# Rings of six slots instead of eight, one half of the query weights loaded once, and four rows gathered ahead of the last score

## The chip, the cores and the metric

One core of one Trainium2 chip runs the whole program in one launch. The metric is the device time of one execution in microseconds (us); the time before is the median of three runs.

## The reference, cut to what matters

Two transformer blocks run one after the other over 16 meta tokens and 256 real tokens of width 1024, all in fp32. The first block mixes tokens (stick-breaking attention and gated linear attention) and then has a product-key expert layer; the second block has windowed attention, a linear recurrence and a feed-forward layer. The change touches the expert layer. For each of the 256 real tokens, 8 heads pick 16 experts each out of 16384, so 128 experts per token, and each expert is one row of 1024 numbers in a table U and one in a table V:

```python
q = (t @ w_peer_q).reshape(T, PEER_HEADS, 2, PEER_HALF)
s1 = jnp.einsum('thd,hkd->thk', q[:, :, 0], sub_keys1)
s2 = jnp.einsum('thd,hkd->thk', q[:, :, 1], sub_keys2)
...
act = jax.nn.gelu(jnp.einsum('nkd,nd->nk', expert_u[e], xt), approximate=False)
return jnp.einsum('nk,nkd->nd', g * act, expert_v[e])
```

`e` are the picked experts and `g` their softmax gates.

## The kernel before

**Tiles and units.** The 256 tokens are two tiles of 128, one token per partition. A unit is one head of one tile, so there are 16 units, and a unit has 16 rows: row r stands for the k-th pick of each of the 128 tokens (r = 16 u + k, 0 to 255). For each row, GpSimd (POOL) issues two indirect DMAs of 128 table rows of 4 KB each, one from U (L522) and one from V (L528). In this document U(r) and V(r) are the two gathers of row r. VectorE (DVE) then forms the dot product of U(r) with the token (`dot`, L1327), ScalarE (ACT) takes its gelu, weighs it by the gate and writes it on a diagonal (`row_weight`, L772 to L777), and TensorE (PE) multiplies this diagonal with V(r), two 512-column halves of two passes each, so four matmul records a row (L1908), summing the rows of a tile in PSUM.

**The rings.** U(r) lands in slot r mod 8 of the U ring and V(r) in slot r mod 8 of the V ring. U(r) may be issued when the dot of row r-8 is done (`dot_ready`), V(r) when the products of row r-8 are done (`row_used`). POOL issues U(0), V(0), U(1), V(1) and so on in this fixed order, and a wait of one holds all behind it.

**Where the rings lie.** Six blocks `wblk0` to `wblk5` of 2048 KB each hold the weights of each stage in turn; the rings are laid over blocks that the stage no longer needs. Before the change the U ring is `wblk0` and `wblk1`, and the V ring `wblk4` and `wblk5`, four slots in each. Until the last score of the first tile, these blocks hold the query weights (`wblk0` and `wblk4`), the keys and queries (`wblk1`), and the mixed and normalised activations of tile 0 (`mixT_of[0]`, `hn2T_of[0]`, in `wblk5`). So POOL waits for all eight scores of tile 0 (`score_ready`, written by ACT at L717) before U(0). It also waits for the picks of unit u (`uidx_ready`, the end of the routing on DVE, L1317).

**Query weights.** `queries` (L1820) multiplies tile t with `w_peer_q`, whose two halves of 512 columns are loaded for each tile anew: for tile 0 before the gathers, for tile 1 in the midst of them (L426), into `wblk2` and `wblk3`.

**What is woven in.** Row by row, the rest of tile 1's token mixing is woven between the rows of tile 0 (`second_mixing`, on PE, ACT and DVE), then tile 1's queries and scores, and after row 158 the first projections of the second block. The SP queue issues the plain loads, each behind the semaphore that frees its block.

**Order.** Everything is written out by hand: each engine runs its own instruction list in order, and only semaphores order the engines against each other.

Of the kernel before, what the change touches and what calls it, by code (L numbers as in the profile page):

```python
# [12 lines left out]
P = 128  # L13
D = 1024
KD = D // P
# [11 lines left out]
NSUB = P // SUB  # L27

HEADS, NKEYS, TOPK = 8, 128, 16
RING = 8  # L30
UNITS = REAL * HEADS
ALL_ROWS = UNITS * TOPK
TILE_ROWS = HEADS * TOPK
# [18 lines left out]
W_COLS = 512  # L52
# [90 lines left out]
def two_blocks_kernel(nc, x, meta1, meta2, cols, rows, w_in, w_gate, w_out, w_peer_q, keys, expert_u,  # L143
# [7 lines left out]
    with ExitStack() as ctx:  # L151
# [41 lines left out]
        def at(kb, shape, dt=F32):  # L193

            n = 1
            for s in shape:
                n *= s
            a = (area_r if dt is R32 else area)[:, int(kb * 256):int(kb * 256) + n]
            if dt is U32:
                a = a.bitcast(dt)  # L200
            if len(shape) == 1:
                return a
            names = "abcd"[:len(shape)]
            return a.rearrange(f"p ({' '.join(names)}) -> p {' '.join(names)}",
                               **{k: s for k, s in zip(names[1:], shape[1:])})

        def blk(i, shape, dt=F32):

            names = "abcd"[:len(shape)]
            return (wblk_r if dt is R32 else wblk)[i][:, :].rearrange(f"p ({' '.join(names)}) -> p {' '.join(names)}",  # L210
                                           **{k: s for k, s in zip(names[1:], shape[1:])})
# [31 lines left out]
        def late(b, n, shape):  # L243

            names = "abcd"[:len(shape)]
            size = shape[0] * (shape[1] if len(shape) > 1 else 1)
            v = wblk[b][:, 1024 * n:1024 * n + size]
            if len(shape) == 1:
                return v
            return v.rearrange(f"p ({' '.join(names)}) -> p {' '.join(names)}",  # L250
                               **{k: s for k, s in zip(names[1:], shape[1:])})

        mixn_of = [at(8, [D]), at(42, [D])]
        sq_of = [at(4, [2, 512]), at(59, [2, 512])]
        mixT_of = [late(5, 2, [KD, P]), at(63, [KD, P])]
        hn2T_of = [late(5, 3, [KD, P]), at(12, [KD, P])]
        qpT_of = [late(1, 0, [HEADS, P]), at(24.5, [HEADS, P])]
        keyT_of = [late(1, 1, [HEADS, NKEYS]), at(42, [HEADS, NKEYS])]
        hn2_of = [at(54, [D]), at(30, [D])]
# [24 lines left out]
        iota16 = small2[:, 192:208]  # L284
        gla_ss = small2[:, 0:8].rearrange("p (t a) -> p t a", t=2)
        gla_rr = small2[:, 8:16].rearrange("p (t a) -> p t a", t=2)
        uring = [blk((0, 1)[s // 4], [4, D])[:, s % 4, :] for s in range(RING)]
        vring = [blk((4, 5)[s // 4], [4, D])[:, s % 4, :] for s in range(RING)]


        hM2 = at(0, [D])
# [99 lines left out]
        @block.sync  # L391
        def _(sp_q):
            def block_of(src, c0):
                return src.rearrange("(k p) n -> p k n", p=P)[:, :, c0:c0 + W_COLS]

            sp_q.dma_start(h[:, 0, :], x[0:P, :]).then_inc(S("h_loaded0"), 16)
            sp_q.dma_start(h[:, 1, :], x[P:SEQ, :]).then_inc(S("h_loaded1"), 16)
            sp_q.dma_start(hM[0:META, :], meta1).then_inc(S("h_loaded2"), 16)
            sp_q.dma_start(col[:, :], cols).then_inc(S("col_loaded"), 16)
            for q, i in enumerate(W_IN_ORDER):  # L400
                if q == W_HELD:
                    sp_q.dma_start(row[:, :], rows.partition_broadcast(P)).then_inc(S("row_loaded"), 16)
                if q >= W_HELD:

                    sp_q.wait_ge(S("proj_made"), STEP_END[q - W_HELD])
                sp_q.dma_start(blk(q % W_HELD, [KD, W_COLS]), block_of(w_in, i * W_COLS)).then_inc(S(f"w_in_loaded{q}"), 16)
                if q == 0:
                    sp_q.dma_start(wlast[:, :, :], w_in.rearrange("(k p) n -> p k n", p=P)[:, :, 6 * W_COLS:])\
                        .then_inc(S("narrow_loaded"), 16)
                    sp_q.dma_start(wgate[:, :], w_gate).then_inc(S("narrow_loaded"), 16)  # L410


            sp_q.wait_ge(S("proj_made"), STEP_END[2])
            sp_q.dma_start(blk(2, [KD, W_COLS]), block_of(w_out, 0)).then_inc(S("w_out_loaded0"), 16)
            sp_q.wait_ge(S("proj_made"), STEP_END[3])
            sp_q.dma_start(blk(3, [KD, W_COLS]), block_of(w_out, W_COLS)).then_inc(S("w_out_loaded1"), 16)
            sp_q.wait_ge(S("proj_made"), STEP_END[4])
            sp_q.dma_start(blk(0, [KD, W_COLS]), block_of(w_peer_q, 0)).then_inc(S("w_pq_loaded"), 16)
            sp_q.dma_start(blk(4, [KD, W_COLS]), block_of(w_peer_q, W_COLS)).then_inc(S("w_pq_loaded"), 16)
            sp_q.wait_ge(S("proj_made"), len(PJ))  # L420
            sp_q.dma_start(keyT_of[0], keys).then_inc(S("keys_loaded"), 16)


            sp_q.wait_ge(S("mix_made"), 2)
            for i in range(2):
                sp_q.dma_start(blk(2 + i, [KD, W_COLS]), block_of(w_peer_q, i * W_COLS)).then_inc(S("w_pq_loaded"), 16)  # L426
            sp_q.dma_start(keyT_of[1], keys).then_inc(S("keys_loaded"), 16)
            sp_q.wait_ge(S("score_ready"), UNITS)
            sp_q.dma_start(hM2[0:META, :], meta2).then_inc(S("h2_loaded"), 16)
            for i in range(2):  # L430
                sp_q.dma_start(blk(2 + i, [KD, W_COLS]), block_of(w_in2, i * W_COLS)).then_inc(S("w_in2_loaded"), 16)
            sp_q.wait_ge(S("dot_ready"), TILE_ROWS)
            sp_q.dma_start(wtail[:, :, :], w_in2.rearrange("(k p) n -> p k n", p=P)[:, :, 1024:1792])\
                .then_inc(S("w_in2_loaded"), 16)

            sp_q.wait_ge(S("dot_ready"), ALL_ROWS)
            sp_q.dma_start(blk(1, [KD, W_COLS]), block_of(w_out2, W_COLS)).then_inc(S("w_out2_loaded"), 16)
            sp_q.dma_start(blk(0, [KD, W_COLS]), block_of(w_out2, 0)).then_inc(S("w_out2_loaded"), 16)

            w1v = w_ff1.rearrange("(k p) n -> p k n", p=P)  # L440
            w2v = w_ff2.rearrange("(g c p) n -> p g c n", p=P, c=FF_GROUP)

            def load_ff1(g, s):
                sp_q.dma_start(blk(FF_AT[s], [KD, W_COLS]), w1v[:, :, bass.ds(g * W_COLS, W_COLS)])\
                    .then_inc(S(f"w_ff1_loaded{s}"), 16)

            def load_ff2(g, s):
                sp_q.dma_start(blk(FF_AT[s] + 1, [FF_GROUP, D]), w2v[:, bass.ds(g, 1), :, :].rearrange("p g c n -> p (g c) n"))\
                    .then_inc(S(f"w_ff2_loaded{s}"), 16)

            sp_q.wait_ge(S("row_used"), ALL_ROWS)
            load_ff1(0, 0)
            sp_q.wait_ge(S("proj2_made"), len(PJ2))
            load_ff1(1, 1)
            load_ff2(1, 1)
            sp_q.wait_ge(S("o2_made"), 4)
            load_ff2(0, 0)
            with sp_q.Fori(1, FF_PAIRS) as i:
                for s in range(2):

                    sp_q.wait_ge(S("f1_made"), (i * 2 + s - 1) * FF_GROUP)
                    load_ff1(i * 2 + s, s)
                for s in range(2):

                    sp_q.wait_ge(S("f2_group"), i * 2 + s - 1)
                    load_ff2(i * 2 + s, s)
            for t in range(REAL):
                sp_q.wait_ge(S("out_ready"), t + 1)
                sp_q.dma_start(out[t * P:(t + 1) * P, :], h[:, t, :]).then_inc(S("out_stored"), 16)
            sp_q.wait_ge(S("out_stored"), 16 * REAL)  # L470
# [3 lines left out]
        def _(pool):  # L474
# [55 lines left out]
                    in_offset=bass.IndirectOffsetOnAxis(ap=uidx[:, u % 3, k:k + 1], axis=0),  # L530
                ).then_inc(S(f"v_row{r % RING}"), 16)

            pool.wait_ge(S("score_ready"), HEADS)
            for u in range(UNITS):
                pool.wait_ge(S("uidx_ready"), u + 1)
                for k in range(TOPK):
                    gather(u, k)


# [1071 lines left out]
        def _(pe):  # L1611
# [9 lines left out]
            for j in range(6):  # L1621
                t, n = j // 2, ROWS[j // 2]
# [189 lines left out]
            def queries(t, c, ks=range(KD)):  # L1812
                if c == 0 and 0 in ks:
                    pe.wait_ge(S("hn2T_ready"), 2 * t + 2)
                    pe.wait_ge(S("w_pq_loaded"), 32 * t + 32)
                if c >= 2:
                    pe.wait_ge(S("qpT_ready"), t * HEADS + c - 1)
                b = (0, 4)[c // 4] if t == 0 else 2 + c // 4
                for k in ks:
                    ins = nc.tensor.matmul(ps(c % 2)[:, 0:P], w_slice(b, (c % 4) * P, P)[:, k, :], hn2T_of[t][:, k, :],  # L1820
                                           start=(k == 0), stop=(k == KD - 1))
                if KD - 1 in ks:
                    ins.then_inc(S("pq_made"), 1)
# [282 lines left out]
```

## Time and profile before

| | |
|---|---|
| Median of three runs | 1222.47 us (1219.06 to 1224.85) |
| Profiled execution, its own time | 1221.3 us |
| Span of its trace | 1219.6 us |
| Mean granted TensorE clock | 0.943 |
| DMA, whole span | 345.77 MB, 283 GB/s read and written |
| First gather issued, last gather issued | 213.9 us, 899.8 us |

The profiled execution is one execution with a trace. Its own time is 1.7 us longer than the span from the first to the last instruction. The times in the views count from the start of that span. In the views, "idle before <-X" says how long an engine stood still before an instruction and what ended that; "issue" there means that no semaphore was waited for. An SPq line is an instruction of the SP queue, and "to landing" is the time from the start of a DMA's issue to the arrival of its data.

### The profile page before, as it was taken

The numbers are of one execution on the slowest core, as the hardware profiler recorded it, in microseconds if no ns is written. First come the engines' busy times: TensorE is split into PE (matmuls) and PEld (weight loads), VectorE is DVE, ScalarE is ACT, GpSimd is POOL, SyncE is SP. The second block draws the span as 40 slices with busy tenths as digits, with TensorE's granted clock in tenths as the row PEclk, the third lists the DMA queues.
The fourth block names the chain that finished last, engine by engine and source line by source line (L and its number), as shares of the span: only waits on it lengthen the run. The fifth ranks groups of instructions, "written<-read, shape, count | busy, mean of one in ns | idle before, by whom it ended". The sixth has DMA issues, their size and how long they took to land.

```text
span 1219.6 us, 12981 instructions
## 1 busy us (share of the span) xinstructions
PE 1044.0 (86%) x4248; PEld 642.1 (53%) x4248; DVE 692.4 (57%) x1558; ACT 542.9 (45%) x1333; POOL 503.1 (41%) x555
## 2 busy tenths in 40 slices
PE   4989998799988967997667788898986887999996
PEld 4777757344433322552223244443536745998995
DVE  6342224687786655477457766665444654744743
ACT  5333333588554433354246434445332722634542
POOL 1000100777777776777457777776750000000000
PEclk9988798799999998999899999999998987999999
DMA  9421400999999999999999999999985310455420
GB/s 354 173 82 39 168 18 1 349 409 410 408 407 409 409 405 406 409 409 401 403 408 410 409 409 409 409 409 409 406 314 207 138 37 34 150 195 207 175 102 34
DMA packets 106430, 345.77 MB, mean 284 GB/s; under 512 B 10128, under 2 KB 10144, under 8 KB 106240
## 3 DMA queue, kind: packets, MB, share of 16 engines
q0 software_dynamic: 73856, 268.73, 55.5%
q1 hardware_dynamic: 32512, 76.27, 17.1%
q8 instruction: 32, 0.52, 0.2%
q14 instruction: 30, 0.25, 0.1%
HBM read 343.92 MB, written 1.05 MB: 283 GB/s over the span
## 4 chain that ended last, share of the span: by engine, by line
PE 46%; DMA 24%; POOL 11%; ACT 6%; DVE 6%; issue 5%; SPq 0%; DVEq 0%; POOLq 0%
DMA wblk<-in_expert_u,small 23%; PE banks L1668 12%; PE banks L1908 10%; PE banks L1653 8%; PE banks L2043 8%; POOL wblk L528 6%; POOL wblk L522 5%; PE banks L2000 2%; PE banks L1820 2%; DVE wblk L1327 2%; PE banks L1897 1%; PE banks L1803 1%; DMA wblk<-in_w_in 1%; ACT area L777 1%; ACT L772 1%
## 5 line engine op out<-in xcount | busy, mean ns | idle before, releaser
L1908 PE MATMUL banks<-wblk,area 128*128 128x512 f32 x1024 | 510.8, 629 | 108.3 <-ACT area L777 96.4
L1327 DVE SCALAR_TENSOR_TENSOR wblk<-wblk,banks 128x1024 f32<-128x1024 f32 x256 | 312.3, 1220 | 237.7 <-DMA wblk<-in_expert_u,small 237.2
L1908 PEld LDWEIGHTS banks<-wblk,area 128*128 128x128 f32 x1024 | 182.0, 194 | 352.1 <-ACT area L777 194.2
L528 POOL DMA_INDIRECT wblk<-in_expert_v,small x256 | 244.3, 954 | 122.4 <-PE banks L1908 67.3
L522 POOL DMA_INDIRECT wblk<-in_expert_u,small x256 | 241.4, 943 | 121.9 <-issue 70.5
L772 ACT ACTIVATE small<-small 128x1 f32<-128x1 f32 x256 | 51.6, 201 | 327.1 <-DVE wblk L1327 326.5
L777 ACT ACTIVATE area<-ident,small 128x128 f32<-128x128 f32 x256 | 102.9, 402 | 10.4 <-PE banks L1908 2.1
L2043 PE MATMUL banks<-area_r 128*128 128x256 f32 x512 | 95.0, 288 | 2.2 <-DVE area_r L1558 2.2
L1668 PE MATMUL banks<-wblk_r,area_r 128*128 128x512 f32 x384 | 87.8, 389 | 0.0
L2043 PEld LDWEIGHTS banks<-area_r 128*128 128x128 f32 x512 | 82.3, 197 | 2.8 <-DVE area_r L1558 2.6
L1668 PEld LDWEIGHTS banks<-wblk_r,area_r 128*128 128x128 f32 x384 | 71.8, 188 | 14.7
L773 ACT ACTIVATE small<-small 128x1 f32<-128x1 f32 x256 | 75.4, 295 | 8.3
L2043 PE MATMUL banks<-area_r,wblk_r 128*128 128x256 f32 x256 | 73.6, 288 | 0.0
L1668 PE MATMUL banks<-area 64*128 64x128 f32 (+10 forms) x328 | 56.8, 326 | 5.1 <-DVE area L1091 2.6
L1668 PEld LDWEIGHTS banks<-area 64*128 64x128 f32 (+2 forms) x328 | 43.6, 208 | 31.0 <-issue 23.4
L498 POOL TENSOR_SCALAR_AFFINE_SELECT area<-area 128x128 f32<-128x128 f32 x16 | 6.8, 427 | 125.3 <-DVE area L1072 101.8
L1653 PE MATMUL banks<-area_r,wblk_r 128*128 128x256 f32 (+1 forms) x288 | 48.0, 339 | 7.4 <-DVE area_r L1019 4.6
L1653 PEld LDWEIGHTS banks<-area_r,wblk_r 128*128 128x128 f32 x288 | 46.4, 242 | 8.8 <-DVE area_r L1019 4.7
L961 ACT ACTIVATE area<-banks 128x256 f32<-128x256 f32 x32 | 12.3, 384 | 86.9 <-PE banks L2043 86.9
L2043 PEld LDWEIGHTS banks<-area_r,wblk_r 128*128 128x128 f32 x256 | 50.4, 197 | 0.0
L1653 PE MATMUL banks<-wblk_r,area_r 128*128 128x512 f32 (+1 forms) x192 | 48.0, 412 | 0.0
L1593 DVE TENSOR_TENSOR area<-area 128x256 f32<-128x256 f32 x32 | 13.6, 426 | 55.6 <-ACT area L961 55.6
(290 smaller groups left out, 1220.6 us busy)
## 6 DMA issues: line engine op xcount, KB each, us to landing
wblk<-in_w_ff SPq DMA_DIRECT2D x16, 2048.0 KB, 8.3
wblk<-in_w_in SPq DMA_DIRECT2D x8, 2048.0 KB, 12.6
wblk<-in_w_out SPq DMA_DIRECT2D x4, 2048.0 KB, 8.2
wblk<-in_w_peer_q SPq DMA_DIRECT2D x4, 2048.0 KB, 16.4
wblk<-in_expert_u,small POOLq DMA_INDIRECT x256, 15.7
wblk<-in_expert_v,small POOLq DMA_INDIRECT x256, 15.6
area<-in_w_in SPq DMA_DIRECT2D x1, 3072.0 KB, 51.6
row<-in_rows SPq DMA_DIRECT2D x1, 2564.0 KB, 20.4
```

Of the source, the lines that this page charges most:

```text
L522: nc.gpsimd.indirect_dma_start(out=uring[r % RING], out_offset=None, in_=expert_u, in_offset=bass.IndirectOffsetOnAxis(ap=uidx[:, u % 3, k ...
L528: nc.gpsimd.indirect_dma_start(out=vring[r % RING], out_offset=None, in_=expert_v, in_offset=bass.IndirectOffsetOnAxis(ap=uidx[:, u % 3, k ...
L772: link(nc.scalar.activation(ggel[:, p, k:k + 1], dots[:, p, k:k + 1], ACT.Gelu))
L773: link(nc.scalar.activation(gw[:, p, k:k + 1], ggel[:, p, k:k + 1], ACT.Copy, scale=gate[:, u % 3, k:k + 1]))
L777: nc.scalar.activation(diag_of[u // HEADS][:, r % DIAGS, :], ident[:, :], ACT.Copy, scale=gw[:, p, k:k + 1])\
L1327: nc.vector.scalar_tensor_tensor(out=uring[r % RING], in0=uring[r % RING], scalar=1.0, in1=dot_banks(u // HEADS)[:, :], op0=ALU.mult, op1= ...
L1653: ins = nc.tensor.matmul(out_, w, x_, start=(k == 0 and i == 0), stop=(k == KD - 1 and i == 2))
L1668: return nc.tensor.matmul(o, a, b, start=start, stop=stop, skip_group_check=True)
L1820: ins = nc.tensor.matmul(ps(c % 2)[:, 0:P], w_slice(b, (c % 4) * P, P)[:, k, :], hn2T_of[t][:, k, :], start=(k == 0), stop=(k == KD - 1))
L1908: ins = nc.tensor.matmul(pairs[t][:, 512 * half:512 * half + 512], diag_of[t][:, r % DIAGS, :], vring[r % RING][:, 512 * half:512 * half + ...
L2000: ins = nc.tensor.matmul(banks2[t][:, 512 * i:512 * i + 512], mixT2[:, k, t * P:t * P + P], w_slice(i, 0, W_COLS)[:, k, :], start=(k == 0) ...
L2043: ins = nc.tensor.matmul(ps(c)[:, 0:SEQ], w[:, k, :], x_[:, k, :], start=(k == 0 and n == 0), stop=(k == KD - 1 and n == 2))
```

## The change

The rings get six slots each. The U ring's slots 0 to 3 stay in `wblk0` and its slots 4 and 5 are the first two quarters of `wblk1`; the V ring's slots 0 to 3 stay in `wblk4` and its slots 4 and 5 are the other two quarters of `wblk1`. So `wblk5` is free of rings: it takes the second half of the query weights, which stays there for both tiles. The activations `mixT_of[0]` and `hn2T_of[0]` move from `wblk5` to `wblk1`. For tile 0 the second half is loaded after the last projection instead of right after the first half. For tile 1 only the first half is loaded. POOL waits for the first four queries of tile 0 (those that read `wblk0`) ahead of U(0), and for all eight scores ahead of U(4). At the end, the two halves of `w_out2` change places in the SP queue, since `wblk1` now holds V slots too.

```diff
-RING = 8
+RING = 6
...
-        mixT_of = [late(5, 2, [KD, P]), at(63, [KD, P])]
-        hn2T_of = [late(5, 3, [KD, P]), at(12, [KD, P])]
+        mixT_of = [late(1, 2, [KD, P]), at(63, [KD, P])]
+        hn2T_of = [late(1, 3, [KD, P]), at(12, [KD, P])]
...
-        uring = [blk((0, 1)[s // 4], [4, D])[:, s % 4, :] for s in range(RING)]
-        vring = [blk((4, 5)[s // 4], [4, D])[:, s % 4, :] for s in range(RING)]
+        uring = [blk(s // 4, [4, D])[:, s % 4, :] for s in range(RING)]
+        vring = [blk((4, 1)[s // 4], [4, D])[:, s % 4 + s // 4 * 2, :] for s in range(RING)]
...
-            sp_q.dma_start(blk(4, [KD, W_COLS]), block_of(w_peer_q, W_COLS)).then_inc(S("w_pq_loaded"), 16)
             sp_q.wait_ge(S("proj_made"), len(PJ))
+            sp_q.dma_start(blk(5, [KD, W_COLS]), block_of(w_peer_q, W_COLS)).then_inc(S("w_pq_loaded"), 16)
             sp_q.dma_start(keyT_of[0], keys).then_inc(S("keys_loaded"), 16)
...
             sp_q.wait_ge(S("mix_made"), 2)
-            for i in range(2):
-                sp_q.dma_start(blk(2 + i, [KD, W_COLS]), block_of(w_peer_q, i * W_COLS)).then_inc(S("w_pq_loaded"), 16)
+            sp_q.dma_start(blk(2, [KD, W_COLS]), block_of(w_peer_q, 0)).then_inc(S("w_pq_loaded"), 16)
...
             sp_q.wait_ge(S("dot_ready"), ALL_ROWS)
+            sp_q.dma_start(blk(0, [KD, W_COLS]), block_of(w_out2, 0)).then_inc(S("w_out2_loaded"), 16)
+            sp_q.wait_ge(S("row_used"), ALL_ROWS)
             sp_q.dma_start(blk(1, [KD, W_COLS]), block_of(w_out2, W_COLS)).then_inc(S("w_out2_loaded"), 16)
-            sp_q.dma_start(blk(0, [KD, W_COLS]), block_of(w_out2, 0)).then_inc(S("w_out2_loaded"), 16)
...
-            sp_q.wait_ge(S("row_used"), ALL_ROWS)
             load_ff1(0, 0)
...
-            pool.wait_ge(S("score_ready"), HEADS)
+            pool.wait_ge(S("pq_made"), HEADS // 2)
             for u in range(UNITS):
                 pool.wait_ge(S("uidx_ready"), u + 1)
                 for k in range(TOPK):
+                    if (u, k) == (0, 4):
+                        pool.wait_ge(S("score_ready"), HEADS)
                     gather(u, k)
...
-                    pe.wait_ge(S("w_pq_loaded"), 32 * t + 32)
+                    pe.wait_ge(S("w_pq_loaded"), 16 * t + 32)
...
-                b = (0, 4)[c // 4] if t == 0 else 2 + c // 4
+                b = 5 if c >= 4 else 2 * t
```

On POOL, at the start of the gathers, the list before reads as follows. `wblk0` and `wblk1` are the U ring, `wblk4` and `wblk5` the V ring, and the last two rows are U(8) and V(8), the first that wait for a slot.

```order
L522 DMA wblk0<-in_expert_u,small2 128x1024 [waits uidx_ready,score_ready]
L528 DMA wblk4<-in_expert_v,small2 128x1024
...
L522 DMA wblk1<-in_expert_u,small2 128x1024
L528 DMA wblk5<-in_expert_v,small2 128x1024
...
L522 DMA wblk0<-in_expert_u,small2 128x1024 [waits dot_ready]
L528 DMA wblk4<-in_expert_v,small2 128x1024 [waits row_used]
```

The same place of POOL's list after the change, where the rows that wait for the last score are U(4) and V(4), and the last two rows are U(6) and V(6).

```order
L521 DMA wblk0<-in_expert_u,small2 128x1024 [waits uidx_ready,pq_made]
L527 DMA wblk4<-in_expert_v,small2 128x1024
...
L521 DMA wblk1<-in_expert_u,small2 128x1024 [waits score_ready]
L527 DMA wblk1<-in_expert_v,small2 128x1024
...
L521 DMA wblk0<-in_expert_u,small2 128x1024 [waits dot_ready]
L527 DMA wblk4<-in_expert_v,small2 128x1024 [waits row_used]
```

The wait for the scores has moved from U(0) to U(4), and the waits for a slot from row 8 to row 6.

On the SP queue, the loads from the first half of the query weights for tile 0 to the first load of the second block stand as follows before (`proj_made` counts the projections of the first block, `mix_made` the mixed tiles).

```order
L418 DMA wblk0<-in_w_peer_q 128x8x512 [waits proj_made]
L419 DMA wblk4<-in_w_peer_q 128x8x512
L421 DMA wblk1<-in_keys 128x1024 [waits proj_made]
L426 DMA wblk2<-in_w_peer_q 128x8x512 [waits mix_made]
L426 DMA wblk3<-in_w_peer_q 128x8x512
L427 DMA area<-in_keys 128x1024
L429 DMA area<-in_meta2 16x1024 [waits score_ready]
```

And after the change:

```order
L418 DMA wblk0<-in_w_peer_q 128x8x512 [waits proj_made]
L420 DMA wblk5<-in_w_peer_q 128x8x512 [waits proj_made]
L421 DMA wblk1<-in_keys 128x1024
L425 DMA wblk2<-in_w_peer_q 128x8x512 [waits mix_made]
L426 DMA area<-in_keys 128x1024
L428 DMA area<-in_meta2 16x1024 [waits score_ready]
```

The second half of the query weights has moved behind the wait for the last projection, directly ahead of the keys, and its second load, ahead of the keys of tile 1, is gone.

## Rows read from the trace of the kernel before

**Rows 1.** The page: busy share of the DMA engines in 40 slices of 30.5 us, in tenths, and the gather queue.

```profile
DMA  9421400999999999999999999999985310455420
...
q0 software_dynamic: 73856, 268.73, 55.5%
```

**Rows 2.** Busy time of each engine in stretches of the gathers.

```profile
core 0: us, PE busy (x) PEld busy (x) DVE busy (x) ACT busy (x) POOL busy (x), PEclk, DMA share, GB/s
...
254.00:344.00 90.00, 89.88 (x313) 45.08 (x312) 70.62 (x201) 63.64 (x156) 66.78 (x70) 0.99 1.03 409
344.00:434.00 90.00, 80.06 (x184) 32.00 (x183) 62.47 (x159) 39.85 (x119) 68.05 (x72) 1.00 1.03 408
434.00:474.00 40.00, 25.36 (x51) 8.97 (x50) 19.62 (x46) 16.42 (x41) 27.31 (x28) 0.91 1.03 403
```

**Rows 3.** Waits of the whole span: us in total, times, longest.

```profile
DVE wblk L1327 <- DMA wblk<-in_expert_u,small: 237.2, 212, 9.1
...
POOL wblk L528 <- PE banks L1908: 67.3, 86, 4.0
```

**Rows 4.** POOL's timeline, U(0) and U(1): start, duration, [idle before <-releaser].

```profile
213.90 1.19 POOL L522 DMA_INDIRECT wblk<-in_expert_u,small  x1 [43.27 <-ACT area L717]
...
216.68 0.94 POOL L522 DMA_INDIRECT wblk<-in_expert_u,small  x1 [0.30 <-issue]
```

**Rows 5.** DVE's timeline, the picks of unit 0.

```profile
208.88 0.18 DVE L1317 SCALAR_TENSOR_TENSOR small<-small 128x16 uint32<-128x16 f32 x1
```

**Rows 6.** The SP queue's timeline, tile 0's keys and tile 1's query weights.

```profile
163.28 0.34 SPq L421 DMA_DIRECT2D wblk<-in_keys  x1
435.02 0.99 SPq L426 DMA_DIRECT2D wblk<-in_w_peer_q  x2
```

**Rows 7.** The page's DMA issues: count, KB each, median us to landing.

```profile
wblk<-in_w_out SPq DMA_DIRECT2D x4, 2048.0 KB, 8.2
...
wblk<-in_expert_u,small POOLq DMA_INDIRECT x256, 15.7
...
wblk<-in_keys SPq DMA_DIRECT2D x1, 512.0 KB, 3.4
```

**Rows 8.** PE's timeline, the first query product of tile 0.

```profile
191.16 3.14 PE L1820 MATMUL banks<-wblk 128*128 128x128 f32 x13 [0.78 <-DVE wblk L1195]
```

**Rows 9.** DVE's and PE's timelines: one dot and the same row's products.

```profile
359.78 1.22 DVE L1327 SCALAR_TENSOR_TENSOR wblk<-wblk,banks 128x1024 f32<-128x1024 f32 x1 [0.99 <-DMA wblk<-in_expert_u,small]
...
362.06 1.98 PE L1908 MATMUL banks<-wblk,area 128*128 128x512 f32 x4 [0.58 <-ACT area L777]
```

**Rows 10.** Landing of the V gathers issued from 337 to 380 us.

```profile
DMA to landing us min/median/max: 6.5/6.8/8.2
```

**Rows 11.** POOL's timeline, V(39) and V(41).

```profile
315.42 0.94 POOL L528 DMA_INDIRECT wblk<-in_expert_v,small  x1 [0.30 <-issue]
...
320.92 0.94 POOL L528 DMA_INDIRECT wblk<-in_expert_v,small  x1 [0.54 <-PE banks L1908]
```

**Rows 12.** V gathers up to 317 us, counted; then the landing of the last of them.

```profile
L528 POOL DMA_INDIRECT wblk<-in_expert_v,small x40: 933/937/1450, 215.4 to 315.4; - x40
...
DMA to landing us min/median/max: 7.3/7.3/7.3
```

**Rows 13.** Landing of single gathers: U(0), V(0) and U(1), in this order.

```profile
DMA to landing us min/median/max: 4.4/4.4/4.4
...
DMA to landing us min/median/max: 5.4/5.4/5.4
...
DMA to landing us min/median/max: 6.1/6.1/6.1
```

**Rows 14.** POOL's timeline, V(236) and V(238).

```profile
847.72 0.94 POOL L528 DMA_INDIRECT wblk<-in_expert_v,small  x1 [0.31 <-issue]
...
857.52 0.94 POOL L528 DMA_INDIRECT wblk<-in_expert_v,small  x1 [1.44 <-PE banks L1908]
```

**Rows 15.** Landing of V(236).

```profile
DMA to landing us min/median/max: 16.2/16.2/16.2
```

## Prediction

> **What bounds the kernel now.** I read the page's slices first. The DMA engines are busy at nine tenths or more from slice 7 to slice 27, while the expert rows are gathered; the gather queue moves 268.73 MB [rows 1], which over 512 gathers is 0.525 MB each. The stretches say how hard the limit is: whatever the other engines do, whether PE is busy for 89.88 of 90 us or for 25 of 40, the DMA share stays at its top (1.03) and the rate at 403 to 409 GB/s [rows 2]. The waits agree: DVE stands still 212 times, 237.2 us in all, until a U gather lands, and POOL's only real wait for another engine in the gathers is 67.3 us for PE to free a V slot [rows 3]. So this stage is bytes over rate: one gather costs 0.525/409 = 1.28 us, a row 2.56 us. What the stage starts earlier, or what it needn't move, comes off the end, as long as the queue never runs dry.
>
> That condition has little slack, and it is what six slots touch. POOL issues a gather in 0.94 us and then stands 0.30 us with no semaphore in its way [rows 4], so it cannot issue faster than one in 1.24 us. That is only 0.04 us better than the 1.28 us in which the DMA engines move one. A queue that has run down is refilled at 0.08 us per row; DMA time once lost is never caught up.
>
> **The change part by part.**
>
> *The start.* U(0) is issued at 213.90, released by ACT's last score [rows 4]. The picks of unit 0 are written at 208.88 + 0.18 = 209.06 [rows 5], and the first four queries should be done by then: the first began at 191.16 [rows 8], and all eight with their scores were over before 213.90, so at an even pace half of them are done at about 202.5. So U(0) waits for the picks and, with the same 0.3 us to the issue, goes at 209.4: **4.5 us earlier**. By the time POOL reaches U(4), eight gathers or 9.9 us later, at 219.3, the last score is long written, so the moved wait costs nothing. The consumers follow: ACT's scores end before 213.9, and the first dot can't start before about 213.8, since U(0) took 4.4 us to land [rows 13].
>
> *The query weights.* One load of 2048 KB, 2.097 MB, leaves the saturated stage; two of them were issued at 435.02 [rows 6]. At 409 GB/s it is 5.13 us, at the 403 of that stretch 5.20 [rows 2]. I take **-5.1**. Nothing can hide this, since the DMA engines have no free time there. The load for tile 0 that now waits for the last projection starts at about 163.3, where the keys start now [rows 6]. In a quiet stretch 2048 KB land in 8.2 us, and the keys behind it in 3.4 [rows 7]: at most 11.6 us, so both are there by 175. PE needs the weights at 191.16 [rows 8]: 16 us of cover, cost nothing.
>
> *The rings, in steady running.* A slot comes round after 6 rows, 6 x 2.56 = 15.4 us, instead of 20.5. Where nothing else is in the way, a dot starts as U lands (359.78) and the products of that row end at 362.06 + 1.98 = 364.04 [rows 9]; V lands one gather after U, at 361.06, so its slot is held for 3.0 us, and POOL adds 0.3. This leaves 12.1 us between issue and landing. At 408 GB/s [rows 2] the median landing took 6.8 us, the least 6.5 [rows 10]. So in steady running six slots keep the queue filled, although the median over all gathers is 15.7 us [rows 7]: that is queueing, not need. U slots are freed by the dot and have more room.
>
> *The rings, where PE is late.* From 254 to 344 PE has no free time, because tile 1's mixing is woven in [rows 2], and falls behind the landed rows. POOL's waits show how far. V(41) was issued at 320.92, the moment PE had finished row 33 [rows 11]. With six slots it is V(39) that waits for row 33. Before, V(39) (the 40th V gather) was issued at 315.42 and landed 7.3 us later [rows 11, 12]. So its issue moves by 320.92 - 315.42 = 5.5 us, less what it gains by standing behind fewer others. How long a gather takes when few are queued the first ones show: 4.4 us alone, 5.4 one behind it, 6.1 two behind [rows 13]. At V(39) U(39) and perhaps V(38) are still under way, so I take the middle of the last two, 5.8. The loss is 5.5 - (7.3 - 5.8) = **+4.0 us** of idle DMA. V gathers near it lose less: V(38) by the same reckoning 3.8. The bounds are 2.6 (landing in 4.4) and 5.5 (in 7.3, as before). PE's own pace there isn't touched: it has several landed rows ahead of it, so the rows it finishes move with the start.
>
> Here one page of the Trainium skill says something else. "DMA: Bandwidth & Descriptors", section "Anatomy of one DMA — SWDGE (gpsimd) path", gives about 2.0 us plus the bytes over 436e3 per us, an estimate of 3.2 us for one gather. By it the loss would be 1.4 us and the sum -8.2. The trace doesn't bear it out: even U(0), alone on the engines, took 4.4 us from the start of its issue [rows 13].
>
> *A second place* is near the end: V(238) waited for PE's row 230 and was issued at 857.52 [rows 14]. With six slots that is V(236), which before was issued at 847.72 and landed 16.2 later, at 863.9 [rows 14, 15]. Now it would land at 857.52 + 5.8 = 863.3: in time by 0.6 us. Cost 0, up to 1 if landing takes longer.
>
> *The rest.* The order of the two `w_out2` loads and the moved activations change no instruction's duration, and `wblk1` is free when they are written, as `wblk5` was. Cost nothing.
>
> **Sum.** -4.5 + 4.0 - 5.1 = -5.6 us. The profiled execution took 1221.3 us, which gives 1215.7. The median is 1222.47, 1.2 above it, which gives **1216.8 us**, 0.46% less.
>
> **The rivals.**
> A: an emptied queue lands gathers as fast as the first one, or PE is less late this time; the ring costs 0 to 2.6. Then -9.6 to -7.0, 1213 to 1215.5. For it: the 4.4 us. Against it: 5.4 and 6.1 right behind. The Trainium skill's formula above is of this kind, at 1214.3.
> B: the ring costs more, 5.5 to 8 us. After row 39 the queue is short for hundreds of us, as POOL gains only 0.08 us a row, and each small hitch of POOL or PE, now covered by queued gathers, becomes idle DMA time. Then -4.1 to -1.6, 1218 to 1221. For it: landing of 6.5 to 8.2 at full rate [rows 10], so 5.8 may be a little too short to run at full rate.
> C, slower: the DMA engines need a deep queue to run at 409. If they needed the median 15.7 us between issue and landing, a row would take (15.7 + 3.3)/6 = 3.17 us instead of 2.56, 0.6 us on each of 256 rows, 155 us in all. It decides from a need of 12.1 us on, with 43 us for each us more. Against it speaks the full rate at 6.8.
> D: the dropped load saves nothing because something else than the DMA paces the rows after 435: -0.5, 1222. Against it: the rate of 403 there with all other engines half idle [rows 2].
>
> **How the numbers follow.** The forecast (-4 to -7) has 0.55, A 0.17, B 0.18, C 0.05, D 0.05. This kernel's measurement can tell about 0.5% from no change, 6.1 us. Faster by more than that are A and somewhat over a third of the forecast's own range: 0.40. Within it are the rest of that, B and D, 0.54. Slower: C and a little for what I did not think of, 0.06. The range 1212 to 1221.5 takes in A, the forecast and B.
>
> **What would show it.** Start: U(0) near 209.4, released by DVE, and U(4) without a wait. Ring: POOL waiting for PE more often and from about row 14 on, DMA share below its top between 250 and 345, and V(39) landing within 1 us of 322.2. Weights: one load at about 434 and the rows after it 5 us earlier. The first products after the last gather should start 5 to 6 us earlier and the rest of the span (from 914 on) last as long as before. It is wrong if V(39) lands before 320 or after 324, if the DMA share falls anywhere after 345, or if the DVE waits for U after 480 come with a rate under 405 GB/s.

## The result and the profile after

The changed kernel takes 1212.2 us (median of 20 runs, 1208.9 to 1218.5) against 1219.6 us for the kernel before on the same chips (20 runs). The ratio is 0.9936 with a 95% interval of 0.9924 to 0.9948. That is 7.8 us less, 6.3 to 9.3, or 0.64%; here and below a ratio is turned into us of the 1219.6 (the two medians alone differ by 7.5). The forecast was 5.6 us less. The time lies inside the range; 2.8 us of its distance from the forecast's 1216.8 come from the kernel before, which took 1222.47 in the three runs that the forecast started from. But the gain lies on the other side of the 0.5% line from where most of the chance had been put: it was larger than I made it. The profiled execution took 1213.4 us, with a span of 1211.6.

I went through the profile after in the order of the terms. On the page, the slices, the gather queue and two of the DMA issues (count, KB each, us to landing) answer to [rows 1, 7]:

```profile
DMA  9522220999999999999999999999995310445520
...
q0 software_dynamic: 73856, 268.73, 56.2%
...
wblk<-in_w_peer_q SPq DMA_DIRECT2D x3, 2048.0 KB, 8.0
wblk<-in_expert_u,small POOLq DMA_INDIRECT x256, 9.7
```

The gathers move the same bytes and still fill the DMA engines. Three loads of query weights are left of four, and a U gather now lands in the median after 9.7 us instead of 15.7: fewer are queued.

**The start.** DVE's timeline with the picks of unit 0, then ACT's, where it copies the fourth query, copies the seventh and ends the last score:

```profile
205.98 0.18 DVE L1318 SCALAR_TENSOR_TENSOR small<-small 128x16 uint32<-128x16 f32 x1
```

```profile
199.84 0.28 ACT L714 ACTIVATE wblk<-banks 128x128 f32<-128x128 f32 x1 [1.59 <-PE banks L1821]
...
207.06 0.28 ACT L714 ACTIVATE wblk<-banks 128x128 f32<-128x128 f32 x1 [1.30 <-PE banks L1821]
...
209.89 0.82 ACT L718 ACTIVATE area<-banks 128x256 f32<-128x256 f32 x2 [0.15 <-PE banks L1669]
```

POOL's timeline: U(0), U(4) and V(39), which answer to [rows 4, 11]:

```profile
207.09 1.19 POOL L521 DMA_INDIRECT wblk<-in_expert_u,small  x1 [39.28 <-PE banks L1821]
...
217.32 0.94 POOL L521 DMA_INDIRECT wblk<-in_expert_u,small  x1 [0.30 <-issue]
...
314.25 0.94 POOL L527 DMA_INDIRECT wblk<-in_expert_v,small  x1 [0.54 <-PE banks L1909]
```

U(0) starts before the last score ends at 210.71, where before it waited for it. The row names the queries as what released it, but the fourth one, for which POOL counts, was copied at 199.84, and what ended just ahead of 207.09 was the seventh. The picks, written at 206.16, are the wait that fits; U(0) follows 0.93 us behind them. U(4), the gather that now waits for the scores, had nothing to wait for.

**The rings.** POOL's waits in the first 140 us of the gathers, after and then before:

```profile
POOL wblk L527 <- PE banks L1909: 14.7, 21, 1.4
```

```profile
POOL wblk L528 <- PE banks L1908: 6.9, 16, 0.7
```

The stretches of the kernel after, which answer to [rows 2] (columns as there, the last three granted clock, DMA share and GB/s):

```profile
230.00:250.00 20.00, 17.51 (x51) 7.92 (x52) 18.89 (x61) 15.50 (x39) 14.11 (x16) 0.91 1.03 409
250.00:270.00 20.00, 20.00 (x83) 10.62 (x82) 15.78 (x51) 16.75 (x37) 13.19 (x14) 1.00 0.99 381
270.00:290.00 20.00, 19.94 (x70) 9.96 (x69) 14.96 (x46) 16.36 (x44) 13.44 (x15) 1.00 0.96 370
290.00:310.00 20.00, 20.00 (x81) 10.54 (x80) 14.08 (x39) 13.31 (x30) 13.72 (x16) 1.00 1.01 388
310.00:330.00 20.00, 19.94 (x59) 9.45 (x58) 13.98 (x40) 9.04 (x28) 14.97 (x16) 1.00 1.01 397
330.00:350.00 20.00, 15.76 (x33) 6.18 (x32) 17.51 (x44) 12.64 (x31) 15.31 (x16) 0.91 1.03 406
350.00:370.00 20.00, 16.90 (x43) 6.74 (x41) 13.75 (x37) 7.38 (x25) 15.01 (x16) 1.00 1.02 409
480.00:530.00 50.00, 49.26 (x196) 28.64 (x197) 29.40 (x69) 19.37 (x67) 37.40 (x40) 1.00 1.03 409
```

While PE has no free time, the DMA share leaves its top and the rate falls to 370; once PE has time again, both come back. They leave it once more near the end, where V(235) waits 2.81 us for PE and is issued at 844.40: from 850 to 855 us the share is 0.92 and the rate 316. V(39) landed after

```profile
DMA to landing us min/median/max: 5.6/5.6/5.6
```

so at 319.9, which is 112.8 us behind U(0). Before it was 322.7 - 213.9 = 108.8 [rows 4, 11, 12].

**The weights.** The SP queue issues one load where two were [rows 6], and behind it tile 1's keys:

```profile
432.63 0.37 SPq L425 DMA_DIRECT2D wblk<-in_w_peer_q  x1
433.04 0.58 SPq L426 DMA_DIRECT2D area<-in_keys  x1
```

### The profile page after: what moved, and what is told of

It reads as the page before. It is cut to its first block, busy times and chain, and to the rows that moved or that the text cites. A ratio compares the mean times of both kernels' runs of the same rounds, so it can differ in the third digit from the quotient of the medians.

```text
span 1211.6 us, 12980 instructions
## 1 busy us (share of the span) xinstructions
PE 1044.3 (86%) x4248; PEld 641.9 (53%) x4248; DVE 692.1 (57%) x1558; ACT 543.4 (45%) x1333; POOL 501.4 (41%) x555
## 4 chain that ended last, share of the span: by engine, by line
PE 44%; DMA 25%; POOL 11%; DVE 7%; ACT 7%; issue 6%; SPq 0%; POOLq 0%; DVEq 0%; ACTq 0%
DMA wblk<-in_expert_u,small 24%; PE banks L1669 12%; PE banks L1909 8%; PE banks L1654 8%; PE banks L2044 8%; POOL wblk L527 6%; POOL wblk L521 5%; DVE wblk L1328 3%; PE banks L2001 3%; PE banks L1898 2%; PE banks L1821 1%; PE banks L1804 1%; PE banks L1618 1%; ACT L773 1%; ACT area L778 1%
## 5 line engine op out<-in xcount | busy, mean ns | idle before, releaser
L1909 PEld LDWEIGHTS banks<-wblk,area 128*128 128x128 f32 x1024 | 185.0, 196 | 344.3 <-ACT area L778 184.9
L527 POOL DMA_INDIRECT wblk<-in_expert_v,small x256 | 241.6, 944 | 126.1 <-PE banks L1909 68.5
L1669 PEld LDWEIGHTS banks<-area 64*128 64x128 f32 (+2 forms) x328 | 42.9, 206 | 30.9 <-issue 22.9
L1654 PE MATMUL banks<-area_r,wblk_r 128*128 128x256 f32 (+1 forms) x288 | 44.1, 320 | 6.9 <-DVE area_r L1020 4.1
L2044 PEld LDWEIGHTS banks<-area_r,wblk_r 128*128 128x128 f32 x256 | 49.7, 194 | 0.0
L1654 PEld LDWEIGHTS banks<-area_r,wblk_r 128*128 128x128 f32 x288 | 42.5, 223 | 8.2 <-DVE area_r L1020 4.2
```

What stands on the lines that cost most here:

```text
L527: nc.gpsimd.indirect_dma_start(out=vring[r % RING], out_offset=None, in_=expert_v, in_offset=bass.IndirectOffsetOnAxis(ap=uidx[:, u % 3, k ...
L1654: ins = nc.tensor.matmul(out_, w, x_, start=(k == 0 and i == 0), stop=(k == KD - 1 and i == 2))
L1669: return nc.tensor.matmul(o, a, b, start=start, stop=stop, skip_group_check=True)
L1909: ins = nc.tensor.matmul(pairs[t][:, 512 * half:512 * half + 512], diag_of[t][:, r % DIAGS, :], vring[r % RING][:, 512 * half:512 * half + ...
L2044: ins = nc.tensor.matmul(ps(c)[:, 0:SEQ], w[:, k, :], x_[:, k, :], start=(k == 0 and n == 0), stop=(k == KD - 1 and n == 2))
```

## The table of segments

The gain had to be taken apart with more than one trace of each kernel, so I read the same five numbers from all of them. Start: from the first query product of tile 0 to U(0). The others are from landing to landing of V gathers: V(0) to V(39), V(84) to V(96) (the rows among which the weights of tile 1 arrive), V(156) to V(228) (steady running), and V(0) to V(255), the whole gathering. "Late" starts wait for all scores. The labels are those of the experiments below. All in us; the last column is the timed ratio to before.

| kernel | start | V0-V39 | V84-V96 | V156-V228 | V0-V255 | ratio, 95% interval |
|---|---|---|---|---|---|---|
| before | late 22.7 | 102.0 | 43.8 | 186.1 | 693.1 | |
| before again (c1) | late 22.6 | 102.1 | 43.5 | 186.1 | 693.3 | 1.0008 [0.9992, 1.0023] |
| after | 18.7 | 106.1 | 38.0 | 186.0 | 691.7 | 0.9936 [0.9924, 0.9948] |
| after again (c2) | 17.3 | 104.8 | 37.4 | 186.1 | 689.2 | 0.9936 [0.9911, 0.9960] |
| e1, late start | late 22.7 | 106.3 | 37.3 | 185.9 | 691.2 | 0.9976 [0.9962, 0.9989] |
| e2, both loads | 17.3 | 105.0 | 43.4 | 186.0 | 696.6 | 0.9993 [0.9980, 1.0006] |
| e3, rings of 6 alone | late 22.6 | 106.5 | 42.9 | 186.1 | 697.2 | 1.0031 [1.0012, 1.0050] |
| e4, U 4 and V 8 | 18.7 | 103.4 | 37.9 | 185.6 | 688.5 | 0.9920 [0.9902, 0.9939] |
| e5, U 5 and V 7 | 18.8 | 104.5 | 37.7 | 186.0 | 689.4 | 0.9925 [0.9910, 0.9940] |
| e6, moved load | late 22.7 | 102.6 | - | - | 693.6 | 1.0000 [0.9988, 1.0012] |
| e7, four spare loads | 17.3 | 105.5 | 47.1 | 186.0 | 712.9 | 1.0129 [1.0104, 1.0154] |
| e8, rings of 4 alone | late 22.7 | 122.5 | 43.7 | 193.2 | 733.0 | 1.0276 [1.0250, 1.0302] |

A dash stands where a record is missing. The first query product itself came at 191.2 and 193.9 in the two traces of before and at 188.4 and 192.7 in the two of after. Over all traces it came at 188.8 to 193.9 in the four with the old place of the load and at 188.1 to 192.7 in the eight with the moved one. So the 2.8 us by which the first pair of traces differs ahead of POOL's changed waits is within the chance of single traces, and I leave it out below.

## The experiments

**e1 to e4: each part taken out, and another split of the slots.** The prediction's sum has three terms. e1 undoes the start, e2 the dropped load, and e3 is the kernel before with the short rings alone. e4 keeps the change but deals the twelve slots out anew, four for U and eight for V.

e1:

```diff
-            pool.wait_ge(S("pq_made"), HEADS // 2)
+            pool.wait_ge(S("score_ready"), HEADS)
...
-                    if (u, k) == (0, 4):
-                        pool.wait_ge(S("score_ready"), HEADS)
```

> The changed kernel with the start alone undone: U(0) waits for all eight scores of tile 0 again, rings and weights as changed. Theory (each us that the gathers start earlier comes off the end): between the changed kernel's U(0), issued 0.9 us after the picks of unit 0, and a start 0.3 us after the last score there are 3.9 us, so it takes 3.9 us more than the changed kernel, a ratio of about 0.9968 to the kernel before (the changed one has 0.9936). Rival (the ring stalls behind the late TensorE in any case, so an earlier start is only waited out there): no change, 0.9936. Besides, the first query product of tile 0: if the changed kernel reaches it 2.8 us earlier because of the change, then here too at about 188.4 us; if by chance, anywhere from 187 to 192.

Measured: 0.9976. Against 0.9936 for the change, the start is worth 0.40%, 4.9 us, with some 2 us to both sides. The rival, by which an earlier start is only waited out, asked for no difference and falls. In this trace U(0) again follows the last score:

```profile
213.28 1.19 POOL L521 DMA_INDIRECT wblk<-in_expert_u,small  x1 [43.27 <-ACT area L716]
```

e2 (tile 1's queries read both halves from `wblk2` and `wblk3` again):

```diff
-            sp_q.dma_start(blk(2, [KD, W_COLS]), block_of(w_peer_q, 0)).then_inc(S("w_pq_loaded"), 16)
+            for i in range(2):
+                sp_q.dma_start(blk(2 + i, [KD, W_COLS]), block_of(w_peer_q, i * W_COLS)).then_inc(S("w_pq_loaded"), 16)
...
-                b = 5 if c >= 4 else 2 * t
+                b = (0, 5)[c // 4] if t == 0 else 2 + c // 4
```

> The changed kernel with the second half of the query weights loaded again for tile 1, into the block where it lay before, during the gathers; start and rings as changed. Theory (the DMA engines have no free time there, and the rows' lead jumps by 5.8 us at this load in the two traces): 5.1 to 5.8 us more than the changed kernel, a ratio of about 0.998 to the kernel before. Rival (part of those 5.8 us was chance, or the ring of six and not the load): 0 to 3 us more, 0.9936 to 0.996. First query product of tile 0: at about 188.4 if the change makes it early, 187 to 192 if chance.

Measured: 0.9993, so the dropped load is worth 0.57%, 7.0 us, though the interval of that difference reaches some 2 us to both sides. The traces are finer here: rows 85 to 96 take 42.9 to 43.8 us in the five kernels with both loads and 37.3 to 38.0 in the five with one, 5.8 us apart in the mean.

e3:

```diff
-RING = 8
+RING = 6
```

> The kernel before with rings of six slots and nothing else changed (slots 4 and 5 stay in the blocks where they were). Theory (late TensorE holds V slots in the first tile, and the queue runs dry; 4.0 us up to row 39, 5.4 by row 52 in the changed kernel's trace): 4 to 5.5 us more than the kernel before, a ratio of 1.0033 to 1.0045, all of it between 250 and 350 us. Rival (the loss seen there is the early start waited out, not the ring): 1.000. First query product of tile 0 at 191.2 if the early part differs because of the change, 187 to 192 if by chance.

Measured: 1.0031, 3.8 us longer, again with some 2 us to both sides. The loss is where it was expected: V(0) to V(39) takes 106.5 us instead of 102.0, and rows 157 to 228 take 186.1 as before. The three parts, timed apart, give -4.9 - 7.0 + 3.8 = -8.1 us, the change as a whole -7.8: the parts add up, and the sum of three such differences has some 4 us to both sides.

e4 (V's slots are the quarters of `wblk4` and `wblk1`):

```diff
-RING = 6
+URING, VRING = 4, 8
...
-        uring = [blk(s // 4, [4, D])[:, s % 4, :] for s in range(RING)]
-        vring = [blk((4, 1)[s // 4], [4, D])[:, s % 4 + s // 4 * 2, :] for s in range(RING)]
+        uring = [blk(0, [4, D])[:, s, :] for s in range(URING)]
+        vring = [blk((4, 1)[s // 4], [4, D])[:, s % 4, :] for s in range(VRING)]
```

> The changed kernel with the same twelve slots dealt out otherwise: a U ring of four and a V ring of eight. Theory (it is V slots held by the late TensorE that cost, U slots are freed by the dot 1.2 to 4.8 us after landing): V waits as with eight slots, a U slot comes round in 4 x 2.56 = 10.2 us against 5.8 to land, 0.1 to issue and up to 4.8 held, so the ring's 5.4 us shrink to 0 to 1.5: 4 to 5 us less than the changed kernel, a ratio of about 0.990. Rival (the number of gathers that can be under way is what counts, of whatever kind; or U is now short): the same as the changed kernel, 0.9936, or slower where U waits for its dot.

Measured: 0.9920, 1211.1 us. The theory asked for about 0.990. Of all these kernels it has the lowest ratio, but its interval holds the 0.9936 of the change, so that the time doesn't show a gain. POOL's waits in the same 140 us as above show what was exchanged:

```profile
POOL wblk L521 <- DVE wblk L1328: 6.9, 10, 2.3
POOL wblk L527 <- PE banks L1909: 1.5, 5, 0.3
```

The waits for PE are nearly gone, and half as much waiting for the dots has come in their place. V(0) to V(39) takes 103.4 us instead of 104.8 to 106.5: with six each, the slots of V were the short ones, as the prediction had it, since POOL waits for PE there and hardly for the dots.

**e5: the split between.** The same edit with `URING, VRING = 5, 7`.

> The changed kernel with its twelve slots dealt out as five for U and seven for V. With four for U and eight for V POOL's waits turned from TensorE (14.7 us in the changed kernel from 210 to 350 us) to the dots (6.9 us), and the ring still cost about 2 us. Theory (each ring costs what its own consumer holds): with seven V slots V(40) waits for row 33, 2.7 us later than with eight, less 1.3 for the shorter queue, so about 1.4 us at row 40; a U slot comes round in 12.8 us against at most 10.7 needed, so no wait for dots. The stretch from V(0) to V(52) should take 136.5 to 137.5 us (before 135.2, changed 140.7, four and eight 137.3), a ratio of about 0.991 to the kernel before. Rival (only the sum of slots counts): 140.7 us and 0.9936.

Measured: 0.9925. It cannot be told from e4. V(0) to V(52), for which 136.5 to 137.5 us were expected, took 138.1, less than the 139.2 to 141.1 of the kernels with six slots each, so the theory was right in kind and short in size.

**e6 and the controls.** In the first pair of traces the queries of tile 0 came earlier in the changed kernel, ahead of every wait that was meant to gain. e6 is the kernel before with the moved load alone (it still goes to `wblk4`); c1 and c2 are the two kernels once more.

```diff
-            sp_q.dma_start(blk(4, [KD, W_COLS]), block_of(w_peer_q, W_COLS)).then_inc(S("w_pq_loaded"), 16)
             sp_q.wait_ge(S("proj_made"), len(PJ))
+            sp_q.dma_start(blk(4, [KD, W_COLS]), block_of(w_peer_q, W_COLS)).then_inc(S("w_pq_loaded"), 16)
```

> The kernel before with one edit: the second half of tile 0's query weights is loaded after the last projection, as in the changed kernel. It tests whether the earlier arrival at the first query product (191.2 and 193.3 us in two kernels with the old load, 188.1, 188.4, 190.6 and 192.3 in four with the moved one) comes from this move. Theory (chance: the arrivals follow the pattern of stretches at half the granted clock, which begins before any instruction differs): ratio 1.000 within 0.0015. Rival (the moved load frees the early part): 2 to 3 us less, 0.998.

> The kernel before, unchanged, as a control. Ratio 1.000 within 0.0015; the first query product anywhere from 187 to 194 us if its arrival is chance, at 191.2 within 0.5 if it belongs to the program. Segments of the gathers as in the first trace within 0.5 us: V(0) to V(52) 135.2, V(84) to V(96) 43.8.

> The changed kernel, unchanged, as a control on the same chip as the new deal of slots. Ratio 0.9924 to 0.9948 as measured at first, if the three parts add up near -8 us; about 0.996 if the traces' parts (start -4.4, ring +5.3, weights -5.7, together -4.8 us) are the whole and the first measurement was lucky. First query product within 0.5 us of 188.4 if it belongs to the program, 187 to 194 if chance.

Measured: 1.0000 for e6, 1.0008 and 0.9936 for the controls. The moved load costs and gives nothing that can be seen (its interval is 1.5 us to both sides), and it isn't needed for an early arrival: the changed kernel shows 188.4 and 192.7, and e8, with the load in its old place, 188.8. The two traces of the changed kernel differ in the queries as well. PE's timeline, the first group of query products, after and then c2:

```profile
188.35 6.65 PE L1821 MATMUL banks<-wblk 128*128 128x128 f32 x32 [0.78 <-DVE wblk L1196]
```

```profile
192.71 5.20 PE L1821 MATMUL banks<-wblk 128*128 128x128 f32 x32 [0.78 <-DVE wblk L1196]
```

The same 32 products take 6.65 us in one and 5.20 in the other. Over these products the granted clock is 0.55 in the first and 0.72 in the second, so the first ran more of them at the lower level (1.2 GHz). What PE did just before was the same in both: it stood idle for 3.99 us and then ran eight matmuls in 1.97 us. That is the 1.4 us between starts of 18.7 and 17.3 in the table: the three starts of 17.3 (c2, e2, e7) are those with 0.72, and the other nine traces have 0.55 to 0.56.

**e7: the price of a plain load, measured by adding some.** By then the weights were the term that stood off. Four more loads of the same size, whose bytes nobody uses, go in behind tile 1's keys, each waiting for the one before.

```diff
             sp_q.dma_start(keyT_of[1], keys).then_inc(S("keys_loaded"), 16)
+            for i in range(4):
+                sp_q.dma_start(blk(3, [KD, W_COLS]), block_of(w_peer_q, W_COLS)).then_inc(S("spare_loaded"), 16)
+                sp_q.wait_ge(S("spare_loaded"), 16 * i + 16)
```

> The changed kernel with four extra loads of 2048 KB each, one after the other, during tile 1's score phase; the loaded bytes are not used. It asks what a plain load that runs among the gathers costs. Average-rate theory (the prediction's): 2.10 MB at 409 GB/s is 5.1 us each, so 20.5 us in all, about 1.0168 of the changed kernel's time. Dearer-load theory (from the traces: 20.3 us for the 7.4 MB beside rows 131 to 156 and 5.7 us for one 2.10 MB load beside rows 85 to 96): 5.7 to 5.8 us each, 23 us in all, about 1.019. Still dearer, as the timed pair of both loads against one had it (7.0 us each): 28 us, about 1.023. Against the kernel before: 1.0105, 1.0125 and 1.0165.

Measured: 1.0129, or 0.0193 above the 0.9936 of the changed kernel: 23.5 us, 5.9 per load. V(0) to V(255) takes 712.9 us against a mean of 690.7 for the changed kernel, c2 and e1: 5.6 per load. Both are nearest to the 5.7 to 5.8 of the middle theory. The interval of the ratio, 1.0104 to 1.0154, leaves out the dearest theory's 1.0165 and still just holds the 1.0105 of the mean rate. Part of the difference can be read in the DMA queues of the kernel before, rows 85 to 96 (438.7 to 482.5 us; packets, MB, share of 16 engines' time):

```profile
q0 software_dynamic: 3561, 12.96, 75.0%
q1 hardware_dynamic: 2219, 4.71, 28.0%
```

In these 43.8 us a megabyte of gathers takes 0.750 x 43.8 / 12.96 = 2.53 us of engine time, one of plain loads 0.280 x 43.8 / 4.71 = 2.60. The two shares add up to 1.03, so a load of 2.097 MB costs 2.097 x 2.60 / 1.03 = 5.3 us. Its packets have 4.71 MB / 2219 = 2.1 KB in the mean, those of the gathers 3.6. The Trainium skill ("Perfetto Trace Analysis", section "DMA Optimizations") says that DMAs under 2 KB carry significant overhead each, and that batching them, from 2 KB to 4 KB or 8 KB for example, can raise throughput a lot. Read of packets, the rows here agree in sign and put it at 3%. The two queues differ in more than their packets, so no run shows that the size is the reason.

**e8: rings of four.** How far does the arithmetic of the slots carry? It is the kernel before with one number changed.

```diff
-RING = 8
+RING = 4
```

> The kernel before with rings of four slots and nothing else changed. Start-only theory (a short ring costs only until the pipeline is full, and not in steady running): V(37) has to wait for row 33, so its issue stands near 321 instead of 310 us, the loss until row 52 is 9 to 11 us, and rows 97 to 130 and 157 to 228 take 88 and 186 us as before; time about +9 to +11 us, ratio 1.0075 to 1.009. Deep-queue rival (the gathers run at full rate only with many in flight): rows 97 to 130 take 2.8 us each or more, 95 us or more, and 157 to 228 200 us or more; time over +30 us, ratio 1.025 or more.

Measured: 1.0276, 33.7 us longer: neither theory. The time lies where the deep-queue rival put it, but not for its reason. Steady running first, in the kernel before (rows 97 to 130, then 157 to 228) and in e8:

```profile
482.50:570.40 87.90, 81.78 (x298) 43.14 (x296) 59.29 (x150) 40.89 (x128) 63.20 (x68) 1.00 1.03 409
657.30:843.40 186.10, 160.79 (x471) 75.52 (x469) 122.20 (x302) 83.33 (x249) 136.29 (x146) 1.00 1.03 409
```

```profile
250.00:290.00 40.00, 34.86 (x120) 17.35 (x121) 28.01 (x86) 25.92 (x63) 21.24 (x23) 0.92 0.86 312
...
504.10:593.30 89.20, 81.97 (x297) 43.22 (x296) 59.73 (x152) 41.59 (x130) 63.05 (x68) 1.00 1.02 402
682.20:875.40 193.20, 162.75 (x471) 76.26 (x469) 122.54 (x302) 83.40 (x249) 136.73 (x146) 0.99 1.00 392
```

Even four slots hold 402 and 392 GB/s there, 2.6 to 2.7 us per row, so the deep queue of rival C is out: the rival asked for 2.8 or more. They do lose something, 1.4 us and 7.1 us, over these rows, where the start-only theory had nothing. The prediction's budget says why they nearly hold. Four rows are 10.2 us, less the 3.3 in which a slot is held and reissued, which leaves 6.9, and a gather lands in 6.5 to 6.8 [rows 10]. The start misses by more. V(0) to V(39) loses 20.5 us where 9 to 11 were expected until row 52, and the DMA share falls to 0.86. My reckoning moved V(37) to the moment at which PE had finished row 33 before, 320.92 [rows 11]. In e8 that moment is later by itself:

```profile
329.25 0.94 POOL L528 DMA_INDIRECT wblk<-in_expert_v,small  x1 [0.54 <-PE banks L1908]
```

That is 117.8 us after U(0) instead of 107.0. With rings this short PE no longer has landed rows ahead of it: from 250 to 330 us it stands still for 9.9 us until ACT has written a diagonal (2.2 before), and DVE, which ACT follows, for 26.8 us until U gathers land. So late gathers make PE later, and PE the next gathers, and the premise that PE's own pace isn't touched fails here.

## Why the prediction was off: point by point

**The bound** held. The gathers run at 409 GB/s wherever nothing starves them, and what was taken out of that stage came off the end: V(255) to the end takes 305.7 us before and 306.1 after.

**The start**, forecast -4.5, measured -4.9 (timed) and -4.6 (the means of six late and six early starts in the table, 22.66 and 18.02). A detail was off: from the picks to U(0) it takes 0.93 us and not 0.3, so at an equal clock the gain is only 3.9; in three of the six traces with the early start the queries ran faster as well, which makes it 5.4 there. Whether the change has a part in that, or whether it is chance like the arrival, stays open.

**The rings**, forecast +4.0, measured +3.8 (timed) and +3.6 (V(0) to V(255): 696.9 for e2 and e3 against 693.3 for before, c1 and e6). The step on V(39) was right, and in the first trace to a tenth of its 4.0, which is partly luck: it was to be issued 107.0 us behind U(0) and to land 5.8 later, and it was issued at 107.2 and landed 5.6 later, 112.8 behind U(0); in the other five kernels with six slots each this is 111.6 to 113.3. My own test "lands before 320" was nevertheless met, by 0.1 us, because I had set it in absolute time and U(0) came 2.3 us before the forecast 209.4. The formula of the Trainium skill ("DMA: Bandwidth & Descriptors", section "Anatomy of one DMA — SWDGE (gpsimd) path"), an estimate of 3.2 us for such a gather, is not borne out by the 5.6, although the -8.2 it led to lies nearer to the result than my own sum. That is luck: it had the rings at 1.4.

POOL did wait for PE in earnest from V(15) on. At the second place I had read V(238) alone; before, V(237) had waited longer, 4.01 us up to its issue at 853.91, and with six slots its row of PE is waited for by V(235), for 2.81 us. The share fell to 0.92 there, so that my sign "if the DMA share falls anywhere after 345" came true. Yet the landings lost nothing: V(228) to V(255) takes 70.4 us, 70.5 before.

**The weights** are the step that failed, the term that was mis-sized: "I take **-5.1**", the load's bytes at the mean rate of the stretch. Timed it is 7.0, in the traces 6.2 (696.9 for e2 and e3, 690.7 for the changed kernel, c2 and e1), 5.8 in rows 85 to 96 alone, and 5.6 to 5.9 per load where loads were added. Of the difference, 0.2 us is explained by the engine time per byte of the plain load's queue (5.3 us for the load), and could have been read before. The other 0.3 to 1.7 us is not explained and its cause stays open; the three traces behind the 690.7 spread over 2.5 us, so part of it may be chance.

**The sum.** Read from the traces it is -4.6 + 3.6 - 6.2 = -7.2 us, inside the interval of the measured -7.8; with the start at an equal clock it is -6.5, inside as well. So the bound, the late PE and the dropped transfer worked as forecast, but of the 1.6 us between the forecast and this sum 1.1 was missed in the weights, and that was enough to cross a line drawn at 6.1. The last gather landed 8.4 us earlier in the first pair of traces, not 5 to 6, of which 2.8 is the chance arrival. The rivals fell: in the traces of e2 and e3 the ring's cost is 3.0 to 4.1 us, neither below 2.6 (A) nor above 5.5 (B), though the timed 3.8 alone, with its 2 us to both sides, would not exclude them; the deep queue (C) is out by the steady rows, and the dropped load does save its time (D).

## What to carry to other kernels

In a stage that is bound by bytes over rate, price a transfer that you take out by its own queue's engine time per byte rather than by the mean rate of the stage, and take that as the least: here it gave 5.3 us against 5.1, and 5.6 to 7.0 was measured. A short ring costs only where a consumer falls behind, and from one trace its price can be read: the time at which the slot now needed came free, less the old issue, less the queueing that goes away; but this holds only while the late consumer still has landed rows ahead of it. Slots look best given to the ring whose consumer is late (here V: eight of the twelve, by the waits of e4 and not yet by its time), and a test of a prediction should be set relative to the event that starts the stage.

## What was not expected of the hardware

Four slots in each ring, eight gathers in flight at most, still ran at 392 to 402 GB/s against 409 with sixteen. One and the same kernel reached its first query product at 188.4 us in one trace and at 192.7 in the other, and ran its first 32 products at granted clocks of 0.55 and 0.72; the timed interval of a whole kernel, 0.1 to 0.3% to each side, is finer than this. And a DMA share that fell to 0.92 for 5 us near the end left the landings as far apart as before.
